# Earlier keys, waits for constants moved, and one attention unit for the short last tile of a hybrid decoder step

### What does this kernel compute?

```
c, z, a, b, dq, dk, dv = split(rmsnorm(x) @ w_in)            # both groups
g_out = gated delta-rule branch(c, z, a, b)                   # 4 heads of 128
q, k = partial_rope(dq), partial_rope(dk); v = dv             # 4 heads, 2 maps of 64 each
w = softmax(q1 k1) - lam * softmax(q2 k2)                     # causal; the sample group also over its cache
a_out = rmsnorm(w @ v) * (1 - lam_init)
x = x + concat(g_out, a_out) @ w_out
x = x + top-2 experts of the best of 4 groups(rmsnorm(x))     # 32 experts, 1024 -> 256 -> 1024
y = rmsnorm(x)
```

### What does the change do?

Three parts. In projection and decode, `norm(5)` to `norm(8)` no longer stand ahead of the first key step; one follows each of the first four score sums. One identity, loaded in the first stage, serves all stages, and the loads of the others are gone. In attention and mixing, the engines no longer wait for `loaded` at the start: only DVE waits for it, behind the queries' copies and ahead of the cast of the mask, and the wait for the twelve constants moves to the first tile's row scaling (`normed(0)`). The four units of tile 8 become one: since only 24 of its rows count, each head takes 32 output rows (`SHARE`) of one 128-row unit. `scores_first` and `weigh_first` address 32 columns of the array per head. The norm of that unit writes `ao_first` (128x128), and four small transfers place its 16 prompt rows by head into `ao`, which is cleared beforehand; the sample rows follow as before.

```diff
@@ phase_project_and_decode, DVE
                 v.tensor_scalar(coef[:, 1:2], coef[:, 1:2], -LAM_INIT, None, ALU.add).then_inc(lam_ready, 1)
-                for k in range(5, TILES):
-                    norm(k)
...
                 if j < STEPS:
                     score(j)
+                if 5 + j < TILES:
+                    norm(5 + j)
@@ recurrence, sample recurrence, attention, experts: SP (attention shown)
-                for dst, src in [(ident[:], A["ident"]), (causal[:], A["causal"]),
+                for dst, src in [(causal[:], A["causal"]),
@@ phase_attention_and_mix
+        SHARE = P // H
-        units = [(k, A_ORDER[k], h) for k in range(TILES) for h in range(H)]
+        units = [(0, A_ORDER[0], H - 1)] + [(k, A_ORDER[k], h) for k in range(1, TILES) for h in range(H)]
@@ SP
+                sp.wait_ge(ao_cleared, 1)
                 sp.wait_ge(ao_ready, 1)
+                for h in range(H):
+                    sp.dma_start(ao[0:tail, 0, h, :], ao_first[h * SHARE:h * SHARE + tail, :]).then_inc(ao_filled, 16)
                 sp.dma_start(ao[tail:tail + BS, 0, :, :].rearrange("p h j -> p (h j)"), A["mix"][LP:LP + BS, HW:2 * HW]).then_inc(ao_filled, 16)
@@ ACT
-                act.wait_ge(loaded, 16 * 4)
...
-                        act.activation(av[:], ps[:, AV_PS, :]..., ACT.Copy).then_inc(av_copied, 1)
+                        heads = H if k else 1
+                        act.activation(av[:, 0:heads, :], ps[:, AV_PS, 0:heads * DV]..., ACT.Copy).then_inc(av_copied, 1)
@@ DVE
-                dve.wait_ge(loaded, 16 * 4)
                 v.tensor_copy(ident_b[:], ident[:]).then_inc(mask_ready, 1)
-                v.tensor_copy(causal_b[:], causal[:]).then_inc(mask_ready, 1)
                 for t in range(TILES):
...
+                dve.wait_ge(loaded, 16 * 3)
+                v.tensor_copy(causal_b[:], causal[:]).then_inc(mask_ready, 1)
+                def norm_first():
+                    dve.wait_ge(osq_ready, 1)
+                    ch.link(v.tensor_reduce(ss[:, 0:1], osq[:, 0:1, :], AX_X, ALU.add))
+                    rsqrt(nc, ch, rn[:, 0:1], ss[:, 0:1], rt[:, 0:1], 1.0 / DV, EPS, times=1.0 - LAM_INIT)
+                    v.scalar_tensor_tensor(ao_first[:], av[:, 0, :], rn[:, 0:1], w_sub[:], ALU.mult, ALU.mult).then_inc(ao_ready, 1)
@@ normed(m)
+                    if m == 0:
+                        dve.wait_ge(consts_loaded, 16 * 12)
@@ ahead of the units
+                ch.link(v.memset(lg[:], -BIG))
+                v.memset(ao[:, 0], 0.0).then_inc(ao_cleared, 1)
                 for c in range(2):
                     maximum(0, c)
-                dve.wait_ge(consts_loaded, 16 * 12)
-                ch.link(v.memset(lg[:], -BIG))
@@ PE
-                pe.wait_ge(loaded, 16 * 4)
+                def scores_first():
+                    t = A_ORDER[0]
+                    wd = (t + 1) * P
+                    for k0 in range(0, wd, 512):
+                        k1 = min(k0 + 512, wd)
+                        for h in range(H):
+                            for c in range(2):
+                                pe.matmul(score_columns(c, k0, k1)[h * SHARE:(h + 1) * SHARE, :], qT[DQ * c:DQ * (c + 1), h, t * P:t * P + SHARE], KT[DQ * c:DQ * (c + 1), h, k0:k1],
+                                          start=True, stop=k1 != wd, skip_group_check=True)
+                    for c in range(2):
+                        for h in range(H):
+                            last = pe.matmul(score_columns(c, wd - P, wd)[h * SHARE:(h + 1) * SHARE, :], ident_b[:, 0:SHARE], causal_b[:], start=False, stop=True, skip_group_check=True)
+                        last.then_inc(s_ps, 1)
+                def weigh_first(i):
+                    t, (j0, j1) = A_ORDER[0], groups[0][i]
+                    pe.wait_ge(wT_ready, i + 1)
+                    for j in range(j0, j1):
+                        for h in range(H):
+                            last = pe.matmul(ps[h * SHARE:(h + 1) * SHARE, AV_PS, 0:DV], wT[:, i % 2, (j - j0) * P + h * SHARE:(j - j0) * P + (h + 1) * SHARE], vals[:, j, h * DV:(h + 1) * DV],
+                                             start=(j == 0), stop=(j == t))
...
                     if m == 0:
-                        pe.wait_ge(e_ready, 2 * H)
-                        pe.wait_ge(ao_filled, 16)
+                        pe.wait_ge(e_ready, 2)
+                        pe.wait_ge(ao_filled, 16 * (H + 1))
```

More of the change, by code:

```diff
@@ L631, in _ @@
             def _(sp):
-                for dst, src in ((ident[:], A["ident"]), (upper[:], A["upper"]), (ones[:], A["ones"]),
+                for dst, src in ((upper[:], A["upper"]), (ones[:], A["ones"]),
                                  (levels[:], A["levels"]), (pairs_t[:], A["pairs_t"]), (rowmask[:], A["rowmask"]),
@@ L681, in _ @@
                 ch = Chain(pool, psteps, 0)
-                pool.wait_ge(c_loaded, 176)
+                pool.wait_ge(c_loaded, 160)
                 pool.wait_ge(gate_c, 1)
@@ L736, in _ @@
                 ch = Chain(act, asteps, 0)
-                act.wait_ge(c_loaded, 176)
+                act.wait_ge(c_loaded, 160)
                 act.wait_ge(gate_a, 1)
@@ L1040, in _ @@
             def _(pe):
-                pe.wait_ge(c_loaded, 176)
+                pe.wait_ge(c_loaded, 160)
                 pe.wait_ge(gate_c, 1)
@@ L1184, in sem @@
             return own("sg_" + n)
-        ident, ones = sb("ident", [P, P]), sb("ones", [P, P])
+        ones = sb("ones", [P, P])
         state = sb("state", [P, N, DV])
@@ L1359, with phase_attention_and_mix @@
 A_ORDER = (TILES - 1, *range(TILES - 1))
-def phase_attention_and_mix(nc, ps, A, keep, arena, x2, w_out, w_row, rows_of, slot_c, wt, gu_loaded):
+def phase_attention_and_mix(nc, ps, A, keep, ident, arena, x2, w_out, w_row, rows_of, slot_c, wt, gu_loaded):
     qk = x2
@@ L1386, in phase_attention_and_mix @@
         av, osq, ao = sb("av", [P, H, DV]), sb("osq", [P, H, DV]), sb("ao", [P, 2, H, DV])
+        ao_first = sb("ao_first", [P, DV])
         ss, rn, rt = sb("ss", [P, H]), sb("rn", [P, H]), sb("rt", [P, H])
@@ L1556, in _ @@
                             act.wait_ge(ao_ready, k)
-                        act.activation(av[:], ps[:, AV_PS, :].rearrange("p (h j) -> p h j", h=H), ACT.Copy).then_inc(av_copied, 1)
+                        heads = H if k else 1
+                        act.activation(av[:, 0:heads, :], ps[:, AV_PS, 0:heads * DV].rearrange("p (h j) -> p h j", h=heads), ACT.Copy).then_inc(av_copied, 1)
                         act.wait_ge(av_copied, k + 1)
-                        act.activation(osq[:], av[:], ACT.Square).then_inc(osq_ready, 1)
+                        act.activation(osq[:, 0:heads, :], av[:, 0:heads, :], ACT.Square).then_inc(osq_ready, 1)
                     mix_part(k, h)
@@ L1648, in mix_part @@
                 def mix_part(k, h):
-                    if h == 0 and is_tile(k - 1):
+                    if h == 0 and k == 1:
+                        norm_first()
+                    if h == 0 and k > 1 and is_tile(k - 1):
                         norm(k - 1)
@@ L1764, in turn_weights @@
                     last.then_inc(wT_ps, 1)
+                def weigh_first(i):
[5 more added lines that the diff above has]
+                                             start=(j == 0), stop=(j == t))
+                    if j1 == t + 1:
+                        last.then_inc(av_ps, 1)
                 def weigh(n, i):
@@ L1843, in mix_part @@
                         turn_normed(k - 2, 1)
-                scores(0)
+                scores_first()
                 for n, (k, t, h) in enumerate(units):
@@ L1854, in _ @@
                             turn_weights(n, i + 1)
-                        weigh(n, i)
+                        if n:
+                            weigh(n, i)
+                        else:
+                            weigh_first(i)
                 for k, h in GAPS:
@@ L2171, in program @@
         ps = ctx.enter_context(nc.psum_tensor("ps", [P, 8, 512], F32))
-        phase_project_and_decode(nc, ps, A, ctx)
-        phase_recurrence(nc, ps, A, ctx)
+        ident = ctx.enter_context(nc.sbuf_tensor("ident", [P, P], F32))
+        phase_project_and_decode(nc, ps, A, ctx, ident)
+        phase_recurrence(nc, ps, A, ctx, ident)
         arena = ctx.enter_context(nc.sbuf_tensor("arena", [P, ARENA], F32))
@@ L2180, in program @@
         gu_loaded = [ctx.enter_context(nc.semaphore(f"gu_loaded{i}")) for i in range(GU_RING)]
-        phase_sample_gdn(nc, ps, A, ctx, arena, x2)
+        phase_sample_gdn(nc, ps, A, ctx, ident, arena, x2)
         with ExitStack() as mixer:
             w_out = mixer.enter_context(nc.sbuf_tensor("w_out", [P, KD, D], F32))
-            phase_attention_and_mix(nc, ps, A, ctx, arena, x2, w_out, w_row, rows_of, slot_c, wt, gu_loaded)
-        phase_experts(nc, ps, A, ctx, arena, w_row, rows_of, gu_loaded)
+            phase_attention_and_mix(nc, ps, A, ctx, ident, arena, x2, w_out, w_row, rows_of, slot_c, wt, gu_loaded)
```

(1 more changed line is left out.)

27 lines of the change are left out of this document (11 added, 16 removed).

### What did one profiled run look like?

One profiled execution on the slowest core, in us unless ns is written; L12 is line 12 of the kernel. 1 busy time (PEld: TensorE's weight loads), 2 busy tenths in 40 slices (PEclk: granted clock), 3 DMA queues, 4 the chain that ended last, 5 costly groups with the idle time before them and its releaser, 6 DMA issues. The chain is left out here.

```text
span 2335.2 us, 20926 instructions
## 1 busy us (share of the span) xinstructions
PE 1699.2 (73%) x7692; PEld 899.8 (39%) x7692; DVE 1360.0 (58%) x1919; ACT 418.9 (18%) x1070; POOL 711.6 (30%) x564
## 2 busy tenths in 40 slices
PE   4896888888887704766767165888885399998890
PEld 2442323232333204666667144445553133333330
DVE  3798889888999136777774444565754211111116
ACT  1200000000000013233332103233431011111111
POOL 1245555564565304233322000000000343333312
PEclk8997999999996656998898557899997599999995
DMA  8478999999999943132110533010100799999986
GB/s 305 166 269 329 424 424 425 424 425 425 422 426 423 368 151 113 59 117 73 64 64 14 185 97 132 23 46 24 45 23 19 313 408 422 422 422 408 414 317 261
DMA packets 122203, 577.29 MB, mean 247 GB/s; under 512 B 25727, under 2 KB 32767, under 8 KB 76254
## 3 DMA queue, kind: packets, MB, share of 16 engines
q0 software_dynamic: 63824, 448.56, 46.7%
q1 hardware_dynamic: 58022, 127.34, 15.2%
q10 hardware_dynamic: 256, 0.07, 0.0%
HBM read 576.15 MB, written 52.15 MB: 269 GB/s over the span
## 5 line engine op out<-in xcount | busy, mean ns | idle before, releaser
L514 PE MATMUL ps<-pd_w_in,pd_xT 128*128 128x512 f32 (+1 forms) x1152 | 485.8, 576 | 0.0
L430 DVE TENSOR_TENSOR pd_keys<-pd_keys,pd_q 128x2048 f32<-128x2048 f32 x128 | 292.9, 2289 | 66.7 <-DMA pd_keys<-in_cache_k,pd_pages 66.1
L514 PEld LDWEIGHTS ps<-pd_w_in,pd_xT 128*128 128x128 f32 x1152 | 220.7, 208 | 279.5 <-issue 279.5
L437 DVE TENSOR_REDUCE pd_s<-pd_keys 128x32 f32<-128x2048 f32 x128 | 291.4, 2278 | 0.0
L291 POOL DMA_INDIRECT pd_keys<-in_cache_k,pd_pages x128 | 171.1, 1337 | 309.1 <-DVE pd_s L437 286.7
L526 PE MATMUL ps<-pd_vals,pd_w 128*32 128x512 f32 x1024 | 160.2, 709 | 122.5 <-DMA pd_vals<-in_cache_v,pd_pages 93.5
L298 POOL DMA_INDIRECT pd_vals<-in_cache_v,pd_pages x128 | 208.8, 1632 | 96.9 <-PE ps L526 39.3
L1491 POOL DMA_DIRECT2D scr_hn<-am_hn x9 | 6.1, 676 | 516.6 <-DVE am_hn L1615 516.6
L2056 PE MATMUL ps<-arena,ex_xT 128*64 128x512 f32 x704 | 156.8, 598 | 0.0
L2085 PE MATMUL ps<-ex_w_d,ex_hhT 128*64 128x512 f32 x512 | 127.4, 643 | 31.1 <-issue 29.9
L343 ACT ACTIVATE pd_out<-ps 128x512 f32<-128x512 f32 (+1 forms) x72 | 38.9, 543 | 558.1 <-PE ps L514 558.1
(11 more groups left out here) (380 smaller groups left out, 2584.7 us busy)
## 6 DMA issues: line engine op xcount, KB each, us to landing
gd_cs<-scr_proj SPq DMA_DIRECT2D x36, 768.0 KB
scr_ys<-ex_y SPq DMA_DIRECT2D x64, 256.0 KB, 8.0
scr_proj<-pd_out SPq DMA_DIRECT2D x63, 256.0 KB, 7.2
pd_w_in<-in_w_in SPq DMA_DIRECT2D x7, 2048.0 KB, 17.9
pd_x<-in_x SPq DMA_DIRECT2D x9, 512.0 KB, 5.5
x<-scr_proj SPq DMA_DIRECT2D x1, 4608.0 KB
am_x<-in_x SPq DMA_DIRECT2D x9, 512.0 KB, 3.6
scr_hn<-am_hn POOLq DMA_DIRECT2D x9, 512.0 KB, 3.1
```

Of the source, the lines that this page charges most:

```text
L430: v.tensor_tensor(keys[:, j % RING], keys[:, j % RING], bc(q[:, b:b + 1, :], P, CHUNK, HW), ALU.mult).then_inc(k_mult, 1)
L437: v.tensor_reduce(s[:, b % 2, CHUNK * i:CHUNK * (i + 1), :], keys[:, j % RING].rearrange("p a (c j) -> p a c j", j=DQ), AX_X, ALU.add).the ...
L514: last = pe.matmul(ps[:, 4 + u % 4, 0:wd], xT[:, t, c * P:(c + 1) * P], w_in[:, n % NW, c, 0:wd], start=(c == 0), stop=(c == KD - 1))
```

### What were the times without the change?

| | us |
|---|---|
| median of 3 runs | 2327.03 |
| lowest, highest | 2322.43, 2328.18 |
| the profiled execution | 2337.24 |
| its span, first to last instruction | 2335.2 |

### What happened to the run time?

The edit saved 2.4% of the run time.

| | kernel before | changed kernel |
|---|---|---|
| median of the runs, us | 2327.61 | 2272.84 |
| lowest, highest | 2322.43, 2337.40 | 2271.52, 2274.26 |
| the profiled execution | 2337.24 | 2273.33 |
| its span | 2335.2 | 2271.5 |
| granted TensorE clock over the span | 0.861 | 0.866 |

The changed kernel takes 0.976 of the time (95% interval 0.9727 to 0.9793): 54.8 us less, where 51.5 were forecast. The time 2272.84 lies in the range given. The two profiled executions differ by more, 63.9 us. The stages of the two traces, each from one first issue to the next, show where this lies; beside them stand the kernel before in a second execution, taken with the experiments, and the changed kernel in a second one.

A forecast was written before the change was run, and what follows sets the result against it. Cached keys and values on the DMA engines bound decode; TensorE with DVE and ACT in turn bounds what follows attention's start. From 2327.0, 11.7 + 0.8 + 39 = 51.5 came off: 2275.5 us, range 2265 to 2292.

The forecast's parts named there:

- The first key: Decode: DVE's first key step waits for the query only, issued at 52.01, 7.1 to land, so 59.1 us.
- From the first key to the first weights: Decode: DVE needs 109.2 us as before plus 14.2 of moved norms, so first weights at 182.5, 11.7 sooner.
- rival (c): More than forecast: key waits vanish behind norms, all eight small tiles overlap, fills overlap; 8 us more, 2268; chance 0.09.
- Part 1: Decode, row scalings moved between key steps: the stage ends 11.7 us sooner, bounds 7 to 14.
- TensorE's cover: Decode: projections start 8.0 us later yet leave TensorE free at 178.1, still 4.4 ahead of the first weights.
- Part 2: One identity for all stages: 0.4 us each in recurrence and sample stages, 0.8 in all, bounds 0 and 1; experts nothing.
- The attention stage: Attention's start to `turn_mix(0)`: earlier transposes, no constants' wait, one unit for tile 8; gain 39 us, bounds 33 to 41.
- SP as what is late next: Attention: SP's queue is full with constants until 1424.3, then five small transfers; `turn_mix(0)` at 1428 instead of 1467.2.
- (a): Attention: the small tiles don't overlap, scores take 16.0 us instead of 4.3; 22 late, 2298; chance 0.08.
- (b): Decode: projections become late as x loads share the DMA engines with key gathers; 11.7 us gain gone, 2287; chance 0.11.
- (d): Mix loop: changed pace costs TensorE its clock, kernel slower; at 0.72 work grows by 82 us, 2357; chance 0.02.
- (e): Attention: the constants' wait only moves, as `w_out` or the p_k and p_v stores are late; some 10 us lost, 2286; chance 0.04.

The follow-up runs named there:

- part 1 alone: Kernel before with norm(5) to norm(8) moved behind the first four score sums; 2315.1 us, 0.9934 of before.
- the waits alone: Changed kernel with four units for tile 8 and norms back ahead of the first key, leaving one identity and moved waits; 2310.5 us, 0.9918 of before.
- either way around the queue: Two runs of the changed kernel: fills issued on ACT's queue, 2272.9 us; fills ahead of seven small constants on SP's queue, 2273.1 us.

### Why was the prediction right, step by step?

**The first key** was forecast at 59.1 with the query as its only wait. It waits for the query alone in every run with the norms moved; it came between 56.94 and 59.04. The 2.2 us in the first trace come from a query that was issued 2.3 sooner there, which differs from run to run.

**From the first key to the first weights** the forecast took 109.2 + 14.2 = 123.4; it was 120.0 in the changed kernel and in part 1 alone. This term was mis-sized. The 109.2 hold waits for keys of 0.80 + 2.23 + 0.93 = 3.96 in the trace of before, and the sum let them stand. In the changed kernel they are 0.20 + 0.66:

```profile
117.41 2.29 DVE L427 TENSOR_TENSOR pd_keys<-pd_keys,pd_q 128x2048 f32<-128x2048 f32 x1 [0.20 <-DMA pd_keys<-in_cache_k,pd_pages]
...
122.56 2.29 DVE L427 TENSOR_TENSOR pd_keys<-pd_keys,pd_q 128x2048 f32<-128x2048 f32 x1 [0.66 <-DMA pd_keys<-in_cache_k,pd_pages]
```

3.1 of the 3.4 us are there. A norm between key steps gives the gathers its 3.5 us. The prediction had named this as a bound (14, "some of the norms' time covering a wait for keys") and as one of the causes of rival (c); it should have been in the sum. The size varies: over all traces these waits are 3.3 to 5.0 with the norms ahead and 0 to 2.2 with the norms between the key steps. Part 1 gave 13.9 by the times and 14.9 to 15.9 in the traces, against 11.7.

**TensorE's cover** was forecast to hold by 4.4 us, with projections done at 178.1. They were done at 176.3, since the last transposes began at 90.89 and not at 93.1; but the weights came sooner too, so the cover held by 0.7 only. The idle time ahead of the value product, forecast at about 4, is 0.74; with the same decode code it is 0.8 to 2.3 in five other traces and none in the run with the wait put back. So the step was right in its sign with next to nothing in hand. The run with the norms three steps later shows the cover gone and its price: 10 to 12 us at the first weights and at the last key step, 5 at decode's end. From the first weights on the stage took as long as before (636.9 and 635.6), so the gain did arrive at its end, as forecast.

**Part 2** was put at 0.8. The recurrence takes 470.3 to 477.5 in the four kernels that load its identity and 470.2 to 476.5 in the others, so nothing can be read off the stage. From SP's first issue to the first gate operation it is 18.5, 15.8, 15.7 and 15.6 in the first four, and 16.6, 15.8 and 15.0 in the changed kernel, its repeat and the waits alone. The size stays open; a gain of 0 to 1 us can't be seen in this spread. In the expert stage the identity was no limit, as forecast:

```profile
1785.95 1.97 PE L2082 MATMUL ps<-ident,ex_xg 128*128 128x128 f32 x8 [26.00 <-DMA ex_xg<-scr_hn,rows_of]
```

**The attention stage** was forecast at 39.2 from SP's first issue to `turn_mix(0)`; it took 38.16. Step by step: the transposes start 0.05 behind the first issue (0.3 forecast). The scores took 2.17 instead of 4.3: all eight small tiles overlap, two row halves by four column groups, which the run with one column group separates. On this point the page of the Trainium skill that was weighed (TensorEngine Tiling (Array Packing), Tiling Modes) agrees with the trace where it lists 64x32 as eight tiles. For the drain at a change of mode that the Trainium skill states on the same page (Key Properties) no row shows an idle time: the masks in 128x32 form begin at 1379.76, where the 64x32 scores end. The prediction's remark that neither would move the sum was right, and it contradicts its rival (c), which counts the eight tiles into a faster kernel. From the weights' end to the end of the products it was 6.5 us (1386.73 to 1393.20), where 7.5 was taken from rows at a low clock; in the repeat it was 7.5, but there the reciprocal stood 17.0 behind the first issue instead of 18.1. So `ao_first` was ready 31.3 behind the first issue (31.2 in the repeat) instead of 35.0 (1423.8 - 1388.77), and it lay 2.5 ahead of SP instead of 0.5. Of these 3.7 us, 3.0 lie ahead of the reciprocal, 2.1 of them in the scores, and 1.0 in the products; copy, square and norm, estimated at 3.6 with no row for the new shapes, took 4.0.

**SP as what is late next** was the step on which the sum of this part rested, and it held: no wait ahead of the fills, 2.6 us gained by either way around the queue, 4.05 lost where the engines were 6.4 later. Its terms had errors that cancel. The constants were done 33.6 behind the first issue (35.5 forecast); of these 1.9 some 0.45 are the identity, 1.05 the load of `w_r`, which held the queue for 8.40 instead of 9.45 as in the repeat of before (8.47). In the twelve traces that load held the queue for 8.1 to 9.9; at 9.45 again `turn_mix(0)` would have stood at 39.2, so that it came a microsecond below the forecast is spread between executions. The four fills held the queue for 2.50, 0.62 each, where 0.35 was taken from the issue of a load, and the sample rows another 0.48: 2.5 us from the first fill to the issue of the sample rows instead of 1.4. Landing and release took 1.86, not 1.66. With 0.1 between constants and fills: 33.6 + 0.1 + 2.5 + 1.9 = 38.1.

**The start of the sum** was the profiled execution, with `turn_mix(0)` at 78.4 from the first issue. The repeat has 73.7, 3.7 less by clock and 1.0 by the load of `w_r`. The new stretch does not vary like that (38.16, 38.39 and, with late norms, 37.97), as it ends with SP's queue and not with TensorE. The median's gain is best read from the times: 13.9 and, for the rest, 54.8 - 13.9 = 40.9. Part 2 and 3 together were forecast at 39.8. Against the repeat the traces would give only 35.5 here, against the first trace 40.2; part 1 alone, with the same code in this stage, showed 78.10. So before's start of attention varies between 73.7 and 78.4, and the median's gain agrees with the upper end; which of the two the timed runs had, no trace of them shows. Here the forecast had luck: from the repeat's trace the same steps would have taken 4 to 5 us less off, about 2280, still in the range. Its own spread of +-7 is not what its bounds add up to, which is 40 to 56 us, 2271 to 2287; the measured 2272.8 lies in both.

**The rivals.** (a) small tiles that don't overlap: fell, 2.17 and not 16. (b) late projections: fell as things are ordered, but was near (0.7 us in hand, in one run 0.5 late), and costs 10 to 12 us up to the last key step if the norms come three steps later. (c) more than forecast: of its three causes the waits for keys are real and gave the gain; the eight tiles are real but only put `ao_first` further ahead of SP, and the fills did not overlap; the median of 2272.8 lies between it and the forecast. (d) lost clock: the mix loop's clock is 0.93 in both traces, fell. (e) the wait moves: fell, by the run of the waits alone and by the run with the wait put back. That the change would not do what it says fell with the 54.8 us.

### What carries over to other kernels?

A wait moved behind work is also a gap in which something else is fetched: when steps that need no DMA are put between steps that do, the DMA waits in the rows shrink, and a sum that keeps them is too small. When several things are taken off a chain, follow what else reaches its end (here SP's queue with constants that nobody needed yet), because it gives the new length, and queue the urgent small transfers ahead of the constants. A profiled execution at a low clock can lengthen a stretch that TensorE bounds (41.1 us instead of 37.4 here), so a stretch of the new kernel should be compared with at least two executions of the old one. And a loss should be read where it arises: the 11.6 us of late projections looked like 5.5 at the stage's end, because the tail behind them was 6 us shorter in that execution.

### What was not expected of the hardware?

- Twenty-four matmuls of 64 rows by 32 columns, 16 of them with 512 columns and 8 with 128, took 2.17 us over eight positions of the array and 7.93 over the two row halves of one column group.
- A fill from SBUF to SBUF of 16 rows of 128 values held the queue for 0.62 us on SP and 2.63 / 4 = 0.66 on ACT, where a small load holds it for 0.36 to 0.43.
- The same code in the same stage was granted 0.75 of the TensorE clock in two executions and 0.87 in a third: 41.1 and 37.4 us. The recurrence had 0.81 or 0.83, but its length does not follow from that alone: 477.5 and 470.8 us both at 0.81.
- One load of the router's weights holds SP's queue for 8.1 to 9.9 us, with everything behind it.
